# Input blocks ahead of weight casts, the memory norm one iteration later, and four staging buffers in a decoder layer on eight cores

**Profiler page.** The page is one execution under the profiler, slowest core; times in us unless marked ns, Lnnn a source line. Parts: engine busy times, 40 slices in busy tenths (PEclk is TensorE's granted clock), DMA queues, the critical chain, the costliest instruction groups (busy, mean ns, idle before and its releaser), DMA issues.

```text
span 1018.6 us, 17040 instructions; the slowest of 8 cores (1005.4 to 1019.1 us)
## 1 busy us (share of the span) xinstructions
PE 912.0 (90%) x5911; PEld 532.3 (52%) x5911; DVE 431.2 (42%) x965; ACT 463.2 (45%) x819; POOL 193.6 (19%) x246
## 2 busy tenths in 40 slices
PE   2468799998897879999989999999999999999993
PEld 1346677785575533333334555565566556555562
DVE  3235426746755454757474611112221112224444
ACT  2254344644544364666556334343325333345543
POOL 2067056256456100000001000000000000001112
PEclk9779899997989798999999999999999999999997
DMA  8758805301013913656568800440042200001112
GB/s 173 162 110 128 190 26 106 125 23 62 20 46 61 174 41 130 180 142 170 169 163 136 154 1 1 83 83 1 1 83 37 47 1 1 1 1 73 74 74 114
DMA packets 27890, 85.73 MB, mean 84 GB/s; under 512 B 4224, under 2 KB 12704, under 8 KB 22816
## 3 DMA queue, kind: packets, MB, share of 16 engines
q0 software_dynamic: 9280, 42.03, 23.6%
q1 hardware_dynamic: 18528, 42.63, 12.2%
HBM read 113.34 MB, written 13.34 MB: 124 GB/s over the span
## 4 chain that ended last, share of the span: by engine, by line
PE 80%; DMA 5%; DVE 5%; ACT 4%; issue 3%; POOL 1%; DVEq 0%; ACTq 0%; POOLq 0%; SPq 0%
PE ps L361 75%; DMA xT<-xp 4%; PE ps L655 1%; ACT sq L861 1%; DMA mk_p<-stg 1%; POOL rst L1650 1%; ACT ez L861 1%; PE ps L697 1%; DVE hT L1282 1%; PE ps L824 1%; ACT L861 1%; DVE cum L1302 1%; ACT rst L861 1%; DVE S L1282 0%; DVE mixO L1356 0%
## 5 line engine op out<-in xcount | busy, mean ns | idle before, releaser
L361 PE MATMUL ps<-hfT,wup 128*128 128x452 bf16 (+1 forms) x1280 | 227.4, 338 | 0.4 <-DVE hfT L1282 0.4
L361 PE MATMUL ps<-a,wdn 128*128 128x452 bf16 (+1 forms) x1280 | 227.6, 337 | 0.0
L1592 DVE TENSOR_TENSOR xT<-ps,xT 128x452 f32<-128x452 f32 (+1 forms) x160 | 93.8, 588 | 293.7 <-PE ps L361 293.7
L361 PEld LDWEIGHTS ps<-hfT,wup 128*128 128x128 bf16 x1280 | 124.9, 98 | 99.0 <-issue 0.9
L361 PEld LDWEIGHTS ps<-a,wdn 128*128 128x128 bf16 x1280 | 124.1, 97 | 100.3
L861 ACT ACTIVATE rr<-ps 128x452 f32<-128x452 f32 (+1 forms) x160 | 82.0, 513 | 204.7 <-PE ps L361 203.9
L861 ACT ACTIVATE a<-rr 128x452 bf16<-128x452 f32 (+1 forms) x160 | 87.5, 547 | 15.0 <-ACT rr L861 0.4
L361 PE MATMUL ps<-ex,B 128*128 128x512 bf16 x256 | 60.8, 380 | 0.6 <-DVE ex L1487 0.6
L361 PE MATMUL ps<-hm,A 128*128 128x512 bf16 x256 | 59.4, 387 | 0.0
L861 ACT ACTIVATE sq<-xT 128x1024 bf16<-128x1024 f32 (+1 forms) x40 | 47.0, 1213 | 13.5 <-DMA xT<-xp 13.5
L1282 DVE SCALAR_TENSOR_TENSOR junk<-Kt,qb 128x256 bf16<-128x256 f32 x128 | 45.6, 423 | 15.3 <-DMA Kt<-ck 10.2
(11 more groups left out here) (214 smaller groups left out, 1213.0 us busy)
## 6 DMA issues: line engine op xcount, KB each, us to landing
Kt<-ck SPq DMA_DIRECT2D x16, 1024.0 KB, 6.5
xT<-xp SPq DMA_DIRECT2D x8, 1024.0 KB, 8.4
Vb<-cv POOLq DMA_DIRECT2D x16, 512.0 KB, 7.7
wup<-w_up POOLq DMA_DIRECT2D x8, 1024.0 KB, 10.1
wdn<-w_down POOLq DMA_DIRECT2D x8, 1024.0 KB, 14.4
y_p<-yH SPq DMA_DIRECT2D x8, 904.0 KB, 3.6
wout<-w_out POOLq DMA_DIRECT2D x1, 2048.0 KB, 17.7
xT<-w_km POOLq DMA_DIRECT2D x1, 2048.0 KB, 30.6
```

What stands on the lines that cost most here:

```text
L361: i = e.matmul(out, lhsT=lhs[k], rhs=rhs[k], start=k == 0, stop=k == len(lhs) - 1)
L1592: e.tensor_tensor(out=xv, in0=ps[:, 0:n_], in1=xv, op=ALU.add).then_inc(*S.inc("ps_out_dve", ("dn", p_, b, ct)))
```

**Timings so far.**

| | us |
|---|---|
| time, median of 3 runs (1018.36 to 1022.0) | 1021.41 |
| the profiled execution | 1021.04 |
| span of its slowest core (core 5), from the first to the last instruction | 1019.1 |
| span of its fastest core (core 0) | 1005.4 |
| busy in the page of core 7 (span 1018.6): TensorE | 912.0 |
| ScalarE | 463.2 |
| DVE | 431.2 |
| POOL | 193.6 |

**Task.**

```python
mn = rmsnorm(mem, mem_norm_g)                    # 256 memory tokens x 1024
mk, mv = mn @ w_km, mn @ w_vm                    # both are outputs, too

h = rmsnorm(x, norm_mix_g)                       # x: 2048 tokens x 1024
u, q, k, v, gate, f_low = split(h @ w_in)        # 512, 256, 256, 512, 512, 16
pool = window_means_minus_token(u) @ w_pool * pool_scale   # windows 2, 4, 8, 16
o = gated_linear_attention(q, k, v, log_sigmoid(f_low @ w_forget_up + b) / 16)
x = x + concat(pool, rmsnorm(o) * silu(gate)) @ w_out
x = x + softmax(rmsnorm(x) @ w_qm @ mk.T) @ mv @ w_om      # 4 heads
x = x + relu(rmsnorm(x) @ w_up)**2 @ w_down                # hidden 4096
y = rmsnorm(x)
```

**Change tried.** Three edits.

1. *Loads.* SP issues only the gains behind x0; the other constants come behind x1. POOL issues w_k and the identity after x0 has landed, w_u, w_v, w_g and two small ones after x1, and w_out after x2. SP loads x2 ahead of memT. pooled_rows(0) comes behind the issue of w_out in POOL's list. DVE scales w_pool behind the first scan, and ScalarE and TensorE take the norm of block 1 up before the loop.
2. *The memory norm* moves from the end of b = -1 into b = 0: on TensorE behind the folds, on ScalarE the square ahead of its fold copies and the root behind them, on DVE behind kt(1).
3. *Staging.* Four buffers stg0 to stg3, in the upper half of the place that A takes later. mk copies wait for nothing; mv copies wait for the mk store and the mkT copy of the same buffer; the copies into A wait for all four mv stores.

```diff
+        stg = row([(f"stg{i}", [128, 2, 256], F32) for i in range(4)], 125696)
-        stg = row([(f"stg{i}", [128, 2, 256], F32) for i in range(2)], 203776)
@@ sync_program
             load_x(0)
-            for dst, src in ((gn, gains), (mask, c_mask), (invc, c_invcnt), (glag, gla_g), (psc, pscale), (wpf, w_poolT)):
-                e.dma_start(out=dst[:], in_=src).then_inc(*S.dma("consts", src.tensor.name))
+            e.dma_start(out=gn[:], in_=gains).then_inc(*S.dma("gn", 0))
             q.wait_ge(*S.at("x0", 0))
             load_x(1)
+            for dst, src in ((mask, c_mask), (invc, c_invcnt), (glag, gla_g), (psc, pscale), (wpf, w_poolT)):
+                e.dma_start(out=dst[:], in_=src).then_inc(*S.dma("consts", src.tensor.name))
             q.wait_ge(*S.at("x1", 0))
+            load_x(2)
+            q.wait_ge(*S.at("x2", 0))
             e.dma_start(out=memT[:], in_=memp).then_inc(*S.dma("memT", 0))
             q.wait_ge(*S.at("memT", 0))
-            load_x(2)
-            q.wait_ge(*S.at("x2", 0))
             load_x(3)
@@ pe_program
             z(0)
+            n(1)
...
-                if b + 2 < NBLK:
+                if 0 <= b < NBLK - 2:
                     n(b + 2)
...
                         fold(gi, 1)
+                    mem_norm()
                 kt(nx)
...
-                if b == -1:
-                    mem_norm()
@@ act_program
             root_x(0)
+            sqr_x(1)
             fl(0)
             gate_exp(0)
+            root_x(1)
             decays(0)
...
                 if b == 0:
+                    a.wait_ge(*S.at("memT", 0))
+                    sqr("m", memT[:], ("n", 2))
                     for gi in range(4):
                         ps = take(("fold", gi, 1))
                         e.copy(out=wout[:, gi, 512:1024], in_=ps[:, :]).then_inc(*S.inc("ps_out_act", ("fold", gi, 1)))
+                    ps = take("nm")
+                    a.wait_ge(*S.at("hT", 2))
+                    root("nm", ps[:, 0:256], rstd[:], 1024.0)
...
             def mem_out(name, i):
-                if i >= 2:
-                    a.wait_ge(*S.at(f"stg_out{i % 2}", (name, i - 2)))
-                    a.wait_ge(*S.at(name + "T", i - 2))
...
+                if name == "mv":
+                    a.wait_ge(*S.at(f"stg_out{i}", "mk"))
+                    a.wait_ge(*S.at("mkT", i))
@@ dve_program
+            v.wait_ge(*S.at("gn", 0))
+            h(0)
+            scan(0)
             v.wait_ge(*S.at("consts", "w_poolT"))
...
-            h(0)
-            scan(0)
...
                 kt(nx)
+                if b == 0:
+                    scale_rows("nm", 1, memT, mnT, rstd[:], "mnT", 0)
...
-                if b == -1:
-                    scale_rows("nm", 1, memT, mnT, rstd[:], "mnT", 0)
@@ pool_program
             g_.wait_ge(*S.at("x0", 0))
             load(wk[:], wi_k, "w_k")
+            load(idb[:], c_ident, "w_id")
+            g_.wait_ge(*S.at("x1", 0))
             load(wu_[:], wi_u, "w_u")
             load(wv[:], wi_v, "w_v")
-            load(idb[:], c_ident, "w_id")
             load(wg[:], wi_g, "w_g")
             load(id16[:], c_ident[0:16, 0:16], "w_id16")
             load(sel4[:], c_sel4, "w_sel4")
+            g_.wait_ge(*S.at("x2", 0))
+            load(wout[:], w_out, "w_out")
             pooled_rows(0, range(4))
             keep_u(0)
-            g_.wait_ge(*S.at("w_g", 0))
-            load(wout[:], w_out, "w_out")
             load(wkm, w_km, "w_mk")
```

More of the change, by code:

```diff
@@ L292, in sync_program @@
                 q.wait_ge(*S.at("ps_out_act", ("mk", i)))
-                e.dma_start(out=mk_p[:, 2 * i:2 * i + 2, :], in_=stg[i % 2][:]).then_inc(*S.dma(f"stg_out{i % 2}", ("mk", i)))
+                e.dma_start(out=mk_p[:, 2 * i:2 * i + 2, :], in_=stg[i][:]).then_inc(*S.dma(f"stg_out{i}", "mk"))
             q.wait_ge(*S.at("ps_full", ("mk", 3)))
@@ L298, in sync_program @@
                 q.wait_ge(*S.at("ps_out_act", ("mv", i)))
-                e.dma_start(out=mv_p[:, 2 * i:2 * i + 2, :], in_=stg[i % 2][:]).then_inc(*S.dma(f"stg_out{i % 2}", ("mv", i)))
+                e.dma_start(out=mv_p[:, 2 * i:2 * i + 2, :], in_=stg[i][:]).then_inc(*S.dma(f"stg_out{i}", "mv"))
             q.wait_ge(*S.at("ps_full", ("A", 15)))
@@ L342, in sync_program @@
                 q.wait_ge(*S.at(f"S_out{i % 2}", i))
-            for i in (2, 3):
-                q.wait_ge(*S.at(f"stg_out{i % 2}", ("mv", i)))
+            for i in range(4):
+                q.wait_ge(*S.at(f"stg_out{i}", "mv"))
             for name in ("pool_s", "pool_p", "gla_p"):
@@ L881, in root_x @@
                 if b:
[L882 removed]
+                    a.wait_ge(*S.at("mnT", 0) if b == 3 else S.at("hT", b - 1))
                 root(("n", b), ps[:, 0:BLK], rstd[:], 1024.0)
@@ L956, in mem_out @@
                 ps = take((name, i))
[L957 to L965 removed]
+                if name == "mv":
+                    a.wait_ge(*S.at(f"stg_out{i}", "mk"))
+                    a.wait_ge(*S.at("mkT", i))
+                e.copy(out=stg[i][:].rearrange("p c t -> p (c t)"), in_=ps[:, :]).then_inc(*S.inc("ps_out_act", (name, i)))
             def s_low():
@@ L1053, in act_program @@
                     decays(b + 2)
-                if b == -1:
-                    a.wait_ge(*S.at("memT", 0))
-                    sqr("m", memT[:], ("n", 1))
-                    ps = take("nm")
-                    a.wait_ge(*S.at("hT", 1))
-                    root("nm", ps[:, 0:256], rstd[:], 1024.0)
                 if b == 0:
@@ L1066, in act_program @@
                 if b == 2:
+                    for i in range(4):
+                        a.wait_ge(*S.at(f"stg_out{i}", "mv"))
+                        a.wait_ge(*S.at("mvT", i))
                     for i in range(1, 16, 2):
@@ L1453, in dve_program @@
                         v.wait_ge(*S.at("ps_out_act", ("mk", i)))
-                        e.tensor_copy(out=mkT[:, 2 * i:2 * i + 2, :], in_=stg[i % 2][:]).then_inc(*S.inc("mkT", i))
+                        e.tensor_copy(out=mkT[:, 2 * i:2 * i + 2, :], in_=stg[i][:]).then_inc(*S.inc("mkT", i))
                 if b == 1:
@@ L1457, in dve_program @@
                         v.wait_ge(*S.at("ps_out_act", ("mv", i)))
-                        e.tensor_copy(out=mvT[:, 2 * i:2 * i + 2, :], in_=stg[i % 2][:]).then_inc(*S.inc("mvT", i))
+                        e.tensor_copy(out=mvT[:, 2 * i:2 * i + 2, :], in_=stg[i][:]).then_inc(*S.inc("mvT", i))
                 if b == 2:
+                    for i in range(4):
+                        v.wait_ge(*S.at(f"stg_out{i}", "mv"))
                     for i in range(0, 16, 2):
```

10 lines of the change are left out of this document (2 added, 8 removed).

**Estimate beforehand.** The slowest core's TensorE idle time, chiefly x1's landing and memory-tile stores, with POOL's rows between, was taken as the bound; -12.8 + 1.0 + 2.6 - 8.6 - 0.6 = -18.4 gave 1003.0 us, range 993 to 1010.

**Effect.** New time over old: 0.9838, so faster.

The changed kernel takes 1003.56 us (median of 4 runs, 1002.47 to 1006.93) against 1021.06 (4 runs, 1018.36 to 1022.0) before: a ratio of 0.9838, 95% interval 0.9807 to 0.987. The profiled execution took 1006.93, 14.1 less than the one of before. Core 5 is the slowest again, and its span fell from 1019.1 to 1004.5.

What follows compares the result with a forecast made beforehand.

Steps and rivals of the forecast that it cites:

- the likeliest case: Whole kernel: the forecast itself, 1003.0 us, with its own range of 999 to 1006 and a chance of 0.48.
- the arrival of w_g: Start loads: w_g, issued once x1 lands at 19.5, was to land at 44.0 us, with x2 0.6 later.
- POOL decides: Start: POOL's queue behind x2, not TensorE's path, sets pooled_rows(1) at 66.2 us, by 1 to 4 us.
- The start, -12.8: New load order: pooled_rows(1) starts at 66.2 instead of 78.97 us, 12.8 us earlier.
- The moved norm and the fall of the clock, +1.0 and +2.6: TensorE behind the folds: memory norm's eight matmuls add 1.0 us; a longer wait there drops the clock, adding 2.6.
- Staging, -8.6: Before block 3's norm: four buffers remove 6.0 us of TensorE idling and the 2.6 us clock fall behind it.
- mv, -0.6: At mv: four buffers remove TensorE's 0.55 us wait for DVE's late mv copies, booked as 0.6 us.
- x2 was not late: Start, rival: casts starve x2 until 50 us, start gains only 7.4, total 1008.4 us; chance 0.13.
- The later drops: From 190 to 300 us, rival: the slowest core's clock drops vanish, another 6.6 us go, 996.4 us; chance 0.12.
- The rival of the low clock: TensorE's start and g(1): short bursts run more often at half rate, some 5 us lost, 1008 us; chance 0.15.
- the casts are not what holds x1: Start, rival: x1 is slow for its 1 KB rows, lands at 41.5 again, total 1025.0 us; chance 0.04.

Runs made afterwards that it cites:

- repaired early norm: Changed kernel with ScalarE's square of x2, block 2's norm and its root moved ahead, the first two before g(0): 1003.11 and 1004.46 us in two undisturbed executions.
- fold copies first: Changed kernel with VectorE's four copies of the folded w_out put ahead of its mixed-heads products: 1001.83 us, ratio 0.9803 to the kernel before.
- the last version: Changed kernel with block 2's norm and its root taken early and VectorE's fold copies ahead of the mixed heads: 998.86 us, ratio 0.9781.
- the casts' wait alone: Kernel before, with only the issue of w_u, w_v and w_g put behind a wait for x1: 1018.51 us, ratio 0.9982.
- w_u early: Changed kernel with w_u issued ahead of the wait for x1, w_v and w_g still behind it: 1006.83 us, ratio 0.9859.

**Why the prediction came out, step by step.**

1003.0 was forecast and 1003.56 measured, and the likeliest case held. Two of its steps missed, the arrival of w_g and with it "POOL decides", and on the profiled core the sum was 3.8 us too good (-18.4 against -14.6 at the end of core 5's span).

**The start, -12.8: mis-sized, and the step "POOL decides" was wrong.** On core 5 the second pooling started 9.1 us earlier (69.85 against 78.97), on the mean core 11.3 (67.1 against 78.4). x2 was well placed: 44.1 against 44.6. POOL's queue was too: free at 66.7 against 66.2. The failing step is the arrival of w_g: 49.6 us, not 44.0, and x2 came 5.5 us ahead of it, not 0.6 behind. That x2's date held is luck, then: two thirds of the block had moved before the casts did, and that made up for the late casts. Of the 5.6, x1 itself was 2.3 late (21.8, not 19.5), w_u took 13.7 where the prediction's 4.7 + 6.6 made 11.3, and the rest is the issue, 0.5 us behind x1, and w_v. From w_g on the working held: 13.9 from g(0) to the norm of block 2 (14.3 predicted), and 6.2 from there to the pooling, 2.0 more than before (78.97 less 74.73), for the low clock that was allowed for at up to 3. So the copy of u(1,0), put at 61.8 to 65, came at 69.06, the pooling behind it at 69.85, and TensorE's path decided. The repaired early norm shows it: with that path shortened, and the folds first, POOL starts at its own 66.4. x1's 19.5 was taken from memT's 5.3 us alone; a block alone takes about as long (x2 before, 5.8 us), so that reading did no harm, though the two move in packets of different size (see the last section).

Core 4 had it as forecast, w_g at 20.5 + 23.7 = 44.2, and its TensorE still decided (63.5), because its x2 came at 39.6.

**The moved norm and the fall of the clock, +1.0 and +2.6: the size right for this core, the reason in part.** From the last folds to the projection it was 12.8 us and is 16.1: +3.3. The norm ran at the low level and g(1) took 4.86 instead of 3.66. VectorE's scalings took 4.57 us instead of 3.26 and did not delay the projection. The wait before the folds came to 3.69 us, not 5.5, and the clock fell nonetheless. The other cores tell more. In the kernel before, cores 0, 3, 4 and 6 waited 3.69 to 3.92 us there and ran the two folds at the low clock (1.01 us); cores 1, 2, 5 and 7 waited 3.05 to 3.57 us and ran them at the high one (0.59).

```profile
89.63 1.01 PE L463 MATMUL ps<-wout,wpT 128*128 128x512 bf16 x2 [3.92 <-DVE wout L1438]
```

(Core 3, before; core 5 is in the earlier trace rows.) In the changed kernel all eight wait 3.69 to 3.71 us and have the low clock at the norm. So the longer wait goes with the low clock on all sixteen, but +2.6 is a term of only half of the cores: the others had paid it already. One wait's length is not the whole of it either: with the fold copies first the waits are 0.5 and 1.7 us, and the clock is low behind them on five cores and high on three. The Trainium skill (TensorE: Matmul & The Clock Gate, HAM oscillation — how this bites in real kernels) has it that waits between bursts put the array back to half rate; the trace agrees on the twelve cores that waited 3.69 to 3.92 us. What the move gives back was not priced: 4.8 us, by the experiment that undoes it.

**Staging, -8.6, and mv, -0.6: right for this core.** From the projection to the norm of block 3 the gap fell by 6.6, and from there to the norm of block 4 another 2.8 went (37.4 to 34.6), the clock's 2.6 and mv's bit: -9.4 against -9.2. By itself the edit gave 8.2 in the time; undone in the changed kernel it costs 4.0. That it would be worth less beside the other edits, where w_vm's cast comes earlier before the stores, was not foreseen.

**The sum and the end.** -9.1 + 0.7 (from the pooling to the last folds) + 3.3 - 6.6 - 2.8 = -14.5 at the norm of block 4, and -14.6 at the end of core 5: what was gained early arrived whole. The mean over the cores is -14.6 too. The time fell by 17.5. Some 1.4 of the other 2.9 are the spread of the cores: the slowest stood 6.0 us above the mean before and stands 4.6 above it now. With staging alone it was 1.6; but the new start brings a spread of its own, as g(0) now begins between 44.3 and 49.8 on the eight cores and began between 51.4 and 53.5 before. The rest is not settled; the spread of either kernel's runs, 3.6 and 4.5 us, is larger. That forecast and median agree to 0.6 us is therefore partly chance.

**The rivals.** x2 was not late. The later drops did not vanish: 0.91 from 190 to 300 on core 5 before and after, while core 7 went from 0.91 to 0.95 and cores 0, 2 and 6 from 0.97 to 0.95: who draws the low clock changes, and one still does. The rival of the low clock held in part: the norm of block 2, u(1,0), the memory norm and g(1) ran low, and the first two cost the path 2.0 us. That the casts are not what holds x1 is refuted by x1's 13.0 us when they alone were moved.

**What to carry to other kernels.**

When a load is made earlier, list what its new neighbours are and date every transfer that the next matmul needs, not only the one that was moved: here x1 gained 20 us and w_g lost 9. Two edits that meet at one wait (staging, and whatever moves w_vm's cast) need not add up, so each has to be undone in the changed kernel, not only tried on the old one. With eight cores, read a stage on all of them: a gain that removes the stage's spread can move the slowest core by more than the mean (8.2 against 4.7 us for staging), and a clock fall on one core can be absent on the next.

**What the runs showed of the hardware.**

**In each pair of cores one gets its casts later.** In the changed kernel w_u took 14.1, 12.2, 11.5, 14.3, 10.9, 13.7, 10.7 and 13.9 us on cores 0 to 7: in each pair (0 and 1, 2 and 3, 4 and 5, 6 and 7) one is 1.9 to 3.2 us slower. It is always the core that issued its x1 later (9.5 to 10.0 against 8.4 to 8.7 us). The same holds for every pair of the last version, of the kernel with the casts' wait alone, and of the one with the norm put back. The starts of g(0) differ by 3.3 to 5.5 us within a pair. In the kernel before, w_u took 16.2 to 17.0 on all cores. The Trainium skill (Trainium Architecture — The Big Picture, The hierarchy (trn2)) says that cores 0 and 1, 2 and 3, and so on share one stack of memory; the pairs agree with it. That the shared memory is the cause was not tested.

**A block's load goes packet for packet with the casts that run beside it.** The same 1 MB block load took 31.3 us beside four casts, 18.6 beside w_k and w_u, 12.2 beside w_k, 5.8 alone (x2 in the kernel before). The queues of core 5 in the changed kernel, from 29 to 34 us and from 34 to 39, show why (packets, MB, share of the 16 DMA engines; q0 has the casts, q1 the rest of x2):

```profile
q0 software_dynamic: 84, 0.69, 90.1%
q1 hardware_dynamic: 83, 0.08, 7.8%
```

```profile
q0 software_dynamic: 112, 0.79, 92.8%
q1 hardware_dynamic: 111, 0.11, 8.4%
```

The counts are equal and the bytes are not: a packet of the block has 1 KB, one of these casts 7 to 8 on average. On the other seven cores the counts from 29 to 34 us agree within three, too. The Trainium skill (DMA: Bandwidth & Descriptors, Queues, rings and completion order) states that each engine goes round the queues that have work, one packet at a time, and the trace agrees. So a block gets about a ninth of the bytes while casts run. Of x2's 1040 packets some 350 were left at 27 us, when the casts behind it began to move, and these took until 44.1. As a rate of exchange, each further 1 MB cast beside x1 added 6 to 7 us (12.2, 18.6, and 31.3 with three).

What counts is which casts are moving while the load is, not which was issued first. memT, whose packets mostly have 8 KB (144 of them for 1 MB, against 1040 for a block), was issued 0.5 us ahead of w_out both in the changed kernel and in the one with w_u early. In the first the casts before it had not ended, and it took 18.2 us on core 5; in the second they had, and it took 6.7. Where only the casts' wait was added it was issued 0.5 us ahead of three casts on an empty queue and took 4.9: 116 of its 144 packets had gone by 25.0 us, and none of the casts'.

**The store of a memory tile** took 10.39 us with w_vm's cast issued 5.3 us ahead of the projection, 6.47 with it 8.3 us ahead. The first store ends 0.7 us ahead of the cast's landing at 118.4, the other 0.7 us behind it at 105.0. That the cast's end is what frees the store fits both and was not tested by itself.
